# Gate/up tiles of a float32 transformer block: shared-weight terms as one 512-column matmul, plain tiles in halves of 256 tokens

**Profile.** How to read it: one execution, slowest core, us unless ns; L and a number is a source line. 1 busy time by engine, 2 the same in 40 slices (tenths; PEclk the granted TensorE clock), 3 DMA queues, 4 the chain that set the end, 5 groups by cost and what they waited for, 6 DMA issues and landing times.

```text
span 583.5 us, 9854 instructions
## 1 busy us (share of the span) xinstructions
PE 573.6 (98%) x3517; PEld 511.9 (88%) x3517; DVE 459.5 (79%) x740; ACT 314.6 (54%) x520; POOL 127.5 (22%) x136
## 2 busy tenths in 40 slices
PE   7999999999999999999999999999999999999996
PEld 5878888888888878899999999999999998888884
DVE  4768888888768864779888887978798678888787
ACT  7636666566544544547353544445363465547752
POOL 1111011132200010063423223242423004344100
PEclk9999999999999999999999999999999999999999
DMA  7643433334123470302232313232231449999833
GB/s 296 179 151 111 120 94 108 125 92 127 55 74 120 137 285 36 109 37 72 77 141 77 140 72 144 72 110 106 102 113 72 144 151 286 261 215 205 163 144 144
DMA packets 27322, 76.82 MB, mean 132 GB/s; under 512 B 3194, under 2 KB 3194, under 8 KB 27292
## 3 DMA queue, kind: packets, MB, share of 16 engines
q1 hardware_dynamic: 18204, 54.83, 26.8%
q0 software_dynamic: 9088, 21.61, 16.9%
HBM read 69.06 MB, written 4.22 MB: 126 GB/s over the span
## 4 chain that ended last, share of the span: by engine, by line
PE 96%; DMA 1%; DVE 1%; ACT 1%; issue 0%; SPq 0%; DVEq 0%; ACTq 0%
PE bank L1765 12%; PE bank L1764 12%; PE bank L1763 12%; PE bank L1511 11%; PE bank L1513 11%; PE bank L1512 11%; PE bank L1817 6%; PE bank L1821 6%; PE bank L1819 6%; PE bank L1645 3%; PE bank L1633 2%; PE bank L1557 2%; PE bank L1623 1%; PE bank L1621 1%; DMA x_sb<-in_x 1%; PE bank L1604 1%
## 5 line engine op out<-in xcount | busy, mean ns | idle before, releaser
L1765 PE MATMUL bank<-tok_hi,form_lo 128*128 128x256 f32 x320 | 90.6, 283 | 0.0
L1764 PE MATMUL bank<-tok_lo,form_hi 128*128 128x256 f32 x320 | 90.6, 283 | 0.0
L1763 PE MATMUL bank<-tok_hi,form_hi 128*128 128x256 f32 x320 | 90.6, 283 | 0.0
L1511 PE MATMUL bank<-hn_hi,w_hi 128*128 128x512 f32 (+2 forms) x200 | 78.8, 394 | 0.1
L1513 PE MATMUL bank<-hn_hi,w_lo 128*128 128x512 f32 (+2 forms) x200 | 77.0, 385 | 0.0
L1512 PE MATMUL bank<-hn_lo,w_hi 128*128 128x512 f32 (+2 forms) x200 | 76.8, 384 | 0.0
L1765 PE MATMUL bank<-hn_hi,form_lo 128*128 128x256 f32 x240 | 67.9, 283 | 0.0
L1764 PE MATMUL bank<-hn_lo,form_hi 128*128 128x256 f32 x240 | 67.9, 283 | 0.0
L1763 PE MATMUL bank<-hn_hi,form_hi 128*128 128x256 f32 x240 | 67.9, 283 | 0.0
L1763 PEld LDWEIGHTS bank<-tok_hi,form_hi 128*128 128x128 f32 x320 | 61.4, 192 | 0.0
L1764 PEld LDWEIGHTS bank<-tok_lo,form_hi 128*128 128x128 f32 x320 | 61.4, 192 | 0.0
(11 more groups left out here) (199 smaller groups left out, 1394.2 us busy)
## 6 DMA issues: line engine op xcount, KB each, us to landing
raw<-in_w_in_units SPq DMA_DIRECT2D x24, 512.0 KB, 3.4
raw<-in_w_gate_units SPq DMA_DIRECT2D x22, 512.0 KB, 3.3
raw<-in_w_up_units SPq DMA_DIRECT2D x22, 512.0 KB, 4.2
down_x<-in_w_down POOLq DMA_DIRECT2D x15, 512.0 KB, 11.6
down_y<-in_w_down SPq DMA_DIRECT2D x10, 512.0 KB, 11.6
raw<-in_w_out SPq DMA_DIRECT2D x8, 512.0 KB, 3.3
q_lh<-q_hl POOLq DMA_DIRECT2D x12, 256.0 KB, 2.8
down_x<-in_w_down SPq DMA_DIRECT2D x5, 512.0 KB, 4.3
```

The source lines that it names most:

```text
L1511: nc.tensor.matmul(out_ap, sh, mh, start=first, stop=False)
L1763: nc.tensor.matmul(out_ap, sh, mh, start=first and k == 0, stop=False, skip_group_check=True)
L1764: nc.tensor.matmul(out_ap, sh, ml, start=False, stop=False, skip_group_check=True)
L1765: mm = nc.tensor.matmul(out_ap, sl, mh, start=False, stop=k == HK - 1, skip_group_check=True)
```

**Old kernel.**

| what | value |
|---|---|
| median of three runs | 585.87 us (585.85 to 586.14) |
| profiled execution, its own time | 585.19 us |
| its span | 583.5 us |
| TensorE busy | 573.6 us (98%) |
| VectorE busy | 459.5 us (79%) |
| ScalarE busy | 314.6 us (54%) |
| GpSimd busy | 127.5 us (22%) |
| TensorE clock granted | 0.998 |
| chain that ended last | TensorE 96% |

**Task.**

```python
mixed = jnp.concatenate([merge(moba), merge(fox), conv], axis=-1) @ w_out
x = x + rms_norm(mixed, g_post_mix)
h2 = rms_norm(x, g_pre_ffn)
ff = (jax.nn.silu(h2 @ w_gate) * (h2 @ w_up)) @ w_down
return x + rms_norm(ff, g_post_ffn)
```

**Change tried.** The rounded tokens and the rests of h2 come to stand side by side, 256 of each in turn. In A11 and A12 the two matmuls that share the rounded weights (by rounded tokens, by rests) become one of 512 columns, whose halves land in two halves of a PSUM bank; the third term stays at 256 columns and adds to the first half. The halves have to be summed afterwards: ScalarE copies the second half out and VectorE adds the first, once for P1 and once for C11, before its silu. The plain tiles are done in halves of 256 tokens instead of 384, 128 and 512, with the transposes of the last tokens after the third half tile. The last product of probabilities and values moves one step earlier among the output projection's steps.

```diff
@@ -188,11 +188,13 @@
         o = 0
         x_sb = at("x_sb", o, [P, TT, D])
         h2_f = [at(f"h2_f{t}", o + 4 * KB * t, [P, KT, P]) for t in range(TT)]; o += 16 * KB
-        hn_hi = at("hn_hi", o, [P, KT, SEQ], F32R)
-        hn_lo = at("hn_lo", o + 16 * KB, [P, KT, SEQ], F32R)
-
-        sp_s1, sp_v6, sp_v67, sp_g2 = (at(name, o + (2 * k + 1) * KB, [P, HALF])
-                                       for k, name in enumerate(("sp_s1", "sp_v6", "sp_v67", "sp_g2")))
+        hn = at("hn", o, [P, 2 * KT * SEQ], F32R)
+        hn_hi, hn_lo = (hn[:, KT * SEQ * n:KT * SEQ * (n + 1)].rearrange("p (k n) -> p k n", k=KT) for n in range(2))
+        h2_hl = hn[:, :].rearrange("p (k h two n) -> p k h two n", k=KT, h=2, two=2)
+
+        sp_s1, sp_v6, sp_v67, sp_g2, sp_c11 = (at(name, o + (4 * (n // 2) + 2 + n % 2) * KB, [P, HALF])
+                                               for n, name in enumerate(("sp_s1", "sp_v6", "sp_v67", "sp_g2",
+                                                                         "sp_c11")))
 
         o += 32 * KB
         cat_hi = at("cat_hi", o, [P, KT, SEQ], F32R)
@@ -394,6 +396,9 @@
         form_lo_done = sem("form_lo_done")
         prod = sem("prod")
         s1_done = sem("s1_done")
+        p1_done = sem("p1_done")
+        c11_kept = sem("c11_kept")
+        c11_done = sem("c11_done")
         post = sem("post")
 
         SQ1, SQ2, SQ3, SQ4 = range(4)
@@ -430,6 +435,10 @@
         def raw_count(q):
 
             return 16 * ((U_GU + 2 * PLAIN + 2 * q) // RAW + 1)
+
+        def h2_part(t, b, part):
+
+            return h2_hl[:, 4 * b:4 * b + 4, t // 2, part, P * (t % 2):P * (t % 2 + 1)]
 
         def halves_of(u):
 
@@ -819,7 +828,7 @@
                 for b in range(2):
                     act_e.wait_ge(h2T_done, 2 * t + b + 1)
                     src = bank[:, TBANK[b], :].rearrange("p (k q) -> p k q", q=P)
-                    nc.scalar.copy(hn_hi[:, 4 * b:4 * b + 4, P * t:P * (t + 1)], src).then_inc(h2_hi, 1)
+                    nc.scalar.copy(h2_part(t, b, 0), src).then_inc(h2_hi, 1)
                     if b == 0:
                         act_e.wait_ge(x1_out[t], 16)
                     nc.scalar.copy(h2_f[t][:, 4 * b:4 * b + 4, :], src).then_inc(h2_f_done, 1)
@@ -899,14 +908,18 @@
                 if not isinstance(q, int) or q >= 1:
 
                     act_e.wait_ge(post, q * 5 + (V6 + 1 - 5))
-                nc.scalar.copy(sp_s1[:, :], bank[:, SBANKS[par][0], 0:HALF]).then_inc(s1_done, 1)
+                nc.scalar.copy(sp_s1[:, :], bank[:, SBANKS[par][0], HALF:SEQ]).then_inc(s1_done, 1)
 
             def silu_first(q, par):
 
                 act_e.wait_ge(prod, q * 7 + (P2 + 1))
+                if not isinstance(q, int) or q >= 1:
+
+                    act_e.wait_ge(silu_done, q * 2 + (PLAIN - 1))
+                nc.scalar.copy(sp_c11[:, :], bank[:, SBANKS[par][0], HALF:SEQ]).then_inc(c11_kept, 1)
+                act_e.wait_ge(c11_done, q + 1)
                 act_e.wait_ge(act_done, q + 1)
-                nc.scalar.activation(silu_g[:, par, 0:HALF], bank[:, SBANKS[par][0], 0:HALF], ACT.Silu
-                                     ).then_inc(silu_done, 1)
+                nc.scalar.activation(silu_g[:, par, 0:HALF], sp_c11[:, :], ACT.Silu).then_inc(silu_done, 1)
 
             def forms(q, par, head=True, tail=True):
 
@@ -1227,10 +1240,8 @@
             def evac_h2(t):
                 for b in range(2):
                     dve.wait_ge(h2_f_done, 2 * t + b + 1)
-                    nc.vector.tensor_tensor(hn_lo[:, 4 * b:4 * b + 4, P * t:P * (t + 1)],
-                                            h2_f[t][:, 4 * b:4 * b + 4, :],
-                                            hn_hi[:, 4 * b:4 * b + 4, P * t:P * (t + 1)], ALU.subtract
-                                            ).then_inc(h2_lo, 1)
+                    nc.vector.tensor_tensor(h2_part(t, b, 1), h2_f[t][:, 4 * b:4 * b + 4, :], h2_part(t, b, 0),
+                                            ALU.subtract).then_inc(h2_lo, 1)
 
             def token_sum(m):
 
@@ -1332,9 +1343,21 @@
                     act[:, bass.ds(q + PLAIN, 1), :].rearrange("p o n -> p (o n)")
                 nc.vector.tensor_tensor(dst, up_sb[:, par, :], silu_g[:, par, :], ALU.mult).then_inc(act_done, 1)
 
+            def sum_p1(q, par):
+
+                dve.wait_ge(s1_done, q + 1)
+                nc.vector.tensor_tensor(sp_s1[:, :], bank[:, SBANKS[par][0], 0:HALF], sp_s1[:, :], ALU.add
+                                        ).then_inc(p1_done, 1)
+
+            def sum_c11(q, par):
+
+                dve.wait_ge(c11_kept, q + 1)
+                nc.vector.tensor_tensor(sp_c11[:, :], bank[:, SBANKS[par][0], 0:HALF], sp_c11[:, :], ALU.add
+                                        ).then_inc(c11_done, 1)
+
             def sum_v6(q, par):
 
-                dve.wait_ge(s1_done, q + 1)
+                dve.wait_ge(p1_done, q + 1)
                 dve.wait_ge(prod, q * 7 + (P6 + 1))
                 nc.vector.tensor_tensor(sp_v6[:, :], bank[:, SBANKS[par][1], 0:HALF], sp_s1[:, :], ALU.add
                                         ).then_inc(post, 1)
@@ -1423,6 +1446,7 @@
                     fourth_sum(q + 1, 1 - par)
                 if before:
                     product_of(q - 1, 1 - par)
+                sum_p1(q, par)
                 sum_v6(q, par)
                 if more:
                     form_rest(q + 1, 1 - par, H3A)
@@ -1438,6 +1462,7 @@
                     form_rest(q + 1, 1 - par, H2)
                 else:
                     down_lo(0)
+                sum_c11(q, par)
                 up_first(q, par)
                 if not more:
                     down_lo(1)
@@ -1700,7 +1725,7 @@
                 mix_part(0, n)
                 if n < 2:
                     transpose_step(STEPS - 2 + n)
-                if n == 4:
+                if n == 3:
                     pv(2 * PAIRS - 1)
 
             def h2_tokens(t):
@@ -1725,11 +1750,11 @@
                     if n == (5 if t == TT - 1 else 6):
                         h2_tokens(t - 1)
 
-            def ff_half(slot, b, tokens):
+            def ff_half(slot, b, half):
 
                 for k in range(KT):
-                    mm = product(bank[:, b, tokens], (slot[0][:, k, :], slot[1][:, k, :]),
-                                 (hn_hi[:, k, tokens], hn_lo[:, k, tokens]), k == 0, k == KT - 1)
+                    mm = product(bank[:, b, HALF * half:HALF * (half + 1)], (slot[0][:, k, :], slot[1][:, k, :]),
+                                 (h2_hl[:, k, half, 0, :], h2_hl[:, k, half, 1, :]), k == 0, k == KT - 1)
                 return mm
 
 
@@ -1737,22 +1762,23 @@
             pe.wait_ge(h2_lo, 2 * (TT - 1))
             pe.wait_ge(o_lo, PAIRS)
             pe.wait_ge(v_lo_done, PAIRS)
-            early, late, every = slice(0, SEQ - P), slice(SEQ - P, SEQ), slice(0, SEQ)
+            first, second = 0, 1
             g0, u0 = split_slot(U_GU), split_slot(U_GU + 1)
             g1, u1 = split_slot(U_GU + 2), split_slot(U_GU + 3)
-            ff_half(g0, GU_BANKS[0][0], early)
-            ff_half(u0, GU_BANKS[0][1], early)
-            h2_tokens(TT - 1)
+            ff_half(g0, GU_BANKS[0][0], first)
+            ff_half(u0, GU_BANKS[0][1], first)
 
             pe.wait_ge(mix_normed, 3)
             pe.wait_ge(lo_done, U_GU + 3)
-            ff_half(g1, GU_BANKS[1][0], early)
+            ff_half(g1, GU_BANKS[1][0], first)
+            h2_tokens(TT - 1)
+            pe.wait_ge(lo_done, U_GU + 4)
+            ff_half(u1, GU_BANKS[1][1], first)
             pe.wait_ge(h2_lo, 2 * TT)
-            ff_half(g0, GU_BANKS[0][0], late).then_inc(gate_done, 1)
-            ff_half(u0, GU_BANKS[0][1], late).then_inc(up_done, 1)
-            ff_half(g1, GU_BANKS[1][0], late).then_inc(gate_done, 1)
-            pe.wait_ge(lo_done, U_GU + 4)
-            ff_half(u1, GU_BANKS[1][1], every).then_inc(up_done, 1)
+            ff_half(g0, GU_BANKS[0][0], second).then_inc(gate_done, 1)
+            ff_half(u0, GU_BANKS[0][1], second).then_inc(up_done, 1)
+            ff_half(g1, GU_BANKS[1][0], second).then_inc(gate_done, 1)
+            ff_half(u1, GU_BANKS[1][1], second).then_inc(up_done, 1)
 
             def block_product(bank_no, par, form, mv, first):
 
@@ -1765,8 +1791,19 @@
                     mm = nc.tensor.matmul(out_ap, sl, mh, start=False, stop=k == HK - 1, skip_group_check=True)
                 mm.then_inc(prod, 1)
 
-            def direct(k0, c0):
-                return lambda k: (hn_hi[:, k0 + k, c0:c0 + HALF], hn_lo[:, k0 + k, c0:c0 + HALF])
+            def wide_product(bank_no, par, form, k0, first):
+
+                for k in range(HK):
+                    nc.tensor.matmul(bank[:, bank_no, :], form_hi[par][:, form, k, :],
+                                     h2_hl[:, k0 + k, 0, :, :].rearrange("p two n -> p (two n)"),
+                                     start=first and k == 0, stop=False, skip_group_check=True)
```

(22 more changed lines are left out.)

**Outcome.** Change in run time: -0.17%.

| | before | after |
|---|---|---|
| median | 586.26 us (21 runs) | 585.07 us (21 runs) |
| profiled execution, its time and span | 585.19 / 583.5 us | 588.17 / 586.5 us |
| TensorE busy, matmuls | 573.6 us, 3517 | 573.7 us, 3381 |
| VectorE busy | 459.5 us | 473.8 us |
| ScalarE busy | 314.6 us | 322.6 us |

The ratio after to before is 0.9983, 95% interval 0.9975 to 0.9991: 1.0 us faster (0.5 to 1.5 us), where 2.5 us were forecast. The profiled execution happens to be the slowest of the 21; the other 20 range from 583.69 to 586.43 us. The profiled execution of the kernel before (585.19 us) is in turn 1.1 us faster than its median.

What follows compares the result with a forecast made beforehand. TensorE was taken to set the time, busy all through the gate/up stage. Gains of 0.3 us (first pair), 0.2 us (attention's last product) and 2.0 us (19 later pairs) sum to 2.5 us: 583.4 us, range 582.3 to 585.2.

Steps and rivals of the forecast that it cites:

- The spacing as the price: TensorE in gate/up: only spacing of matmul starts counts, 0.120 us for 256 columns, 0.2267 us for 512, since recorded durations overlap.
- The 512-column products: Gate/up pairs: each 512-column matmul replacing two of 256 saves 0.0133 us, eight places per pair; 2.0 us over 19 pairs.
- The first pair: First gate/up pair: could begin 3.0 us sooner, but VectorE is behind; it ends near 281.3 against 281.6, gain 0.3 us.
- The later pairs: Later gate/up pairs: 2 us of VectorE slack take the added 0.34 us; no new wait, the 2.0 us gain stays.
- The attention's last product one step earlier: Attention's last product, moved one step earlier: may save 0.2 us more.

**Why the prediction was wrong.**

**The main cause of the outcome.** The shorter plain tiles let TensorE reach the first gate/up pair 3.0 us sooner, but VectorE, which makes the sums that the pair's later products need, was no sooner done: from just behind the last tokens' rests to those sums it works without a break. TensorE waited 2.6 us for it, and with the wait its granted clock fell to the 1.2 GHz level, for 3.4 us in one profile and 6.8 in another, which cost 0.73 and 2.15 us against the kernel whose wait was filled with needless matmuls. In the profile whose span equals that of the kernel before, 4.90 us were saved in three places (2.98 in the plain tiles, 1.26 in the later pairs, 0.66 around the attention's last product), and 4.07 us were given back in the first pair alone: it took 14.14 us instead of 10.07. The 0.8 us left lie within the interval of the measured 1.0 us (0.5 to 1.5). (The first 25 us, in untouched code, took 0.8 us longer in that profile and are left out of this count.) This is shown from three sides. With matmuls of 256 columns put back in the changed kernel, the wait and the low clock stay (2.7 us, 587.2 us). A wait of 2.2 us put into the kernel before makes it 3.6 us slower and brings the low clock. With needless matmuls in place of the wait the clock stays at full rate.

**The spacing as the price, right.** The prediction took the distance between starts, not the recorded duration. By durations, two matmuls of 283 ns for one of 389 would have promised 28 us. The pairs gave 1.3 us.

**The 512-column products: right in kind, mis-sized.** The prediction held that each replaced pair of 256-column matmuls saves 0.0133 us, 2.0 us over 19 gate/up pairs. In the alternation of 512 and 256 columns a step took 0.3525 us, against 0.360, so 0.0075 us was saved, and the 19 pairs took 1.3 us less. The spacings had been read from runs of equal matmuls (0.120 and 0.2267 us); alternating, the 512-column one took 0.24 us (305.90 to 306.14) to the next start. The Trainium skill, "TensorE: Matmul & The Clock Gate", section "Wait — 56ns, not 53.3ns?", gives a fixed cost of about 2.5 ns for a matmul at full clock; by it the 160 replaced pairs would save an estimated 0.4 us. Here the trace differs (120 ns for 256 columns is 13 ns over 256 / 2.4 GHz), and the measured 0.0075 us per step decides.

**The first pair: the failing step.** The prediction saw that VectorE was behind and that most of the 3.0 us would be lost. It then put the end of the first pair 0.3 us earlier than before. It came 1.1 us later, counted from the start of the plain tiles (38.0 us, against 36.95), and 2.5 us later in the other profile. So this term of the sum was a loss of 1.1 us where a gain of 0.3 was forecast, the largest part of the miss. Two things were left out, of about the same size in the first of these profiles. One is the clock: a wait of some 2 us at this place is not only its own length. The other is VectorE's chain: the last tokens' transposes now come 8.6 us after the start of the plain tiles instead of 8.3, so the chain starts 0.3 us later, and the added sum of the first product (P1) took 0.45 us of it, not 0.34. With the clock at full rate, in the run with the needless matmuls, the pair still ended 0.4 us later than before (37.3 us), 0.7 later than forecast.

**The clock as a cause.** In all five profiles with one wait of 2.2 us or more in this stage the granted clock fell to 0.50, late in the wait or up to 1.5 us behind it; in the kernel before, with no wait there, and in the two that waited 0.4 us, or 0.8, 1.7 and 0.3 us apart from each other, it stayed at 1.00. It need not fall in every execution: of 33 executions of the changed kernel, 9 show a mean clock of 0.997 or 0.998 and a median of 584.66 us, the other 24 0.996 or less and 585.59 us. The Trainium skill, "TensorE: Matmul & The Clock Gate", section "What's actually happening", says that "the default state is throttled, and activity releases the throttle"; the trace agrees, with 0.50 behind the idle stretch and 1.00 again while matmuls ran.

**The later pairs, right.** The prediction held that ScalarE's and VectorE's added steps fit into their idle time. TensorE had no wait in the later pairs, though VectorE's busy time rose by 14.3 us.

**The attention's last product one step earlier, right in kind.** Forecast 0.2 us, found 0.7 us; the wait of 0.5 us for its rest in the output projection is gone. The 0.5 us above the forecast were luck: they hid a part of what the first pair and the later pairs fell short.

**What stays open.** The price of the low clock in a typical execution: 0.73 and 2.15 us by two profiles, about 0.9 us by the two groups of executions, and about 1.6 us where a wait was put into the kernel before. Then the start: the first full projection product came at 25.23 and 25.54 us in the two profiles of the kernel before, and at 26.05 us or later in all six of the changed kernel and its variants, in untouched code; two profiles against six are few, and no run shows a cause. No run kept the plain tiles as they were beside the 512-column products. And none moved the last tokens' transposes forward, though VectorE stood idle for 2.9 us ahead of its unbroken stretch and the rows to transpose were ready 1.2 us before; that the wait can't be removed is not shown.

**What to carry to other kernels.**

Before shortening TensorE's work in a stage, look at the engine that is second there: if it has no idle time in that stretch, what TensorE gains turns into a wait. Here two new orders of the second engine's sums only moved the wait; what is left to try is an earlier start of its stretch, or less work in it. Price a new wait of TensorE at more than its length when it is some 2 us long, by what a stretch at the lower clock adds. Read the gain of wider matmuls from the spacing of starts in the very pattern that the kernel will issue, not from durations or from runs of equal shapes.

**What was not expected of the hardware.**

- The clock doesn't always fall within the wait: with the wait added to the kernel before, matmuls began again at 280.15 at a clock of 1.00, and it fell to 0.50 at about 281.6, in the middle of full work, until about 285.0. It was so in two other variants, 0.8 and 1.5 us after the matmuls had begun again.
- Alternating 512 and 256 columns takes 0.3525 us for a step, where runs of equal shapes make it 0.2267 + 0.120 = 0.3467 us.
- VectorE's same sum (128x512, two inputs in SBUF) took 1.79 us at 258.38 and 0.68 us at 277.70. This was so in the kernel before as well, 1.79 us at 256.31 and 0.67 at 273.85, where GpSimd was making token sums from 255.75 to 263.2. That GpSimd's work is the cause was not tried.
